# A hybrid attention and state-space layer on eight cores: the opening laid out anew

**Profile.** One profiled execution on the slowest core, in us unless ns is written; L12 is line 12 of the kernel. 1 busy time (PEld: TensorE's weight loads), 2 busy tenths in 40 slices (PEclk: granted clock), 3 DMA queues, 4 the chain that ended last, 5 costly groups with the idle time before them and its releaser, 6 DMA issues.

```text
span 466.0 us, 6040 instructions; the slowest of 8 cores (459.9 to 466.0 us)
## 1 busy us (share of the span) xinstructions
PE 442.0 (95%) x2365; PEld 370.3 (79%) x2365; DVE 290.9 (62%) x338; ACT 247.0 (53%) x348; POOL 219.7 (47%) x99
## 2 busy tenths in 40 slices
PE   4899999997999999999999999999999999998987
PEld 2799889876888878788888888788888878876765
DVE  1782469678878517736376449574442975798682
ACT  3772745827563624872432725855635374455761
POOL 0425272367366753664445427516556544552204
PEclk8599999998999999999999999999999999999899
DMA  7947252275324722442233415123253652157781
GB/s 189 347 163 213 103 152 76 66 198 171 109 91 135 227 90 92 122 149 91 91 135 136 135 47 176 59 82 105 83 176 133 211 198 91 45 185 273 242 276 63
DMA packets 18652, 66.73 MB, mean 143 GB/s; under 512 B 2080, under 2 KB 2368, under 8 KB 18624
## 3 DMA queue, kind: packets, MB, share of 16 engines
q1 hardware_dynamic: 18288, 65.74, 43.6%
q10 hardware_dynamic: 336, 0.61, 0.4%
HBM read 65.80 MB, written 0.54 MB: 142 GB/s over the span
## 4 chain that ended last, share of the span: by engine, by line
PE 79%; DVE 6%; DMA 5%; ACT 4%; issue 3%; POOL 3%; SPq 0%; ACTq 0%; DVEq 0%
PE F L966 43%; PE O L973 14%; PE F L973 6%; PE R L980 5%; PE R L1069 4%; POOL sb_w_split L364 3%; DMA sb_dec<-cs_d 2%; DMA sb_early<-x 2%; PE R L1018 2%; PE O L1053 2%; DMA sb_w_stage<-w_units 1%; PE R L1078 1%; DVE sb_X L364 1%; ACT sb_w_split L474 1%; PE R L1076 1%
## 5 line engine op out<-in xcount | busy, mean ns | idle before, releaser
L364 POOL TENSOR_TENSOR sb_w_split<-sb_w_stage,sb_w_split 128x1024 fp32r<-128x1024 f32 x79 | 196.2, 2497 | 198.2 <-ACT sb_w_split L474 198.1
L966 PE MATMUL F<-sb_X,sb_w_split 128*128 128x512 f32 (+1 forms) x1056 | 228.2, 373 | 0.3 <-POOL sb_w_split L364 0.3
L966 PEld LDWEIGHTS F<-sb_X,sb_w_split 128*128 128x128 f32 x1056 | 186.0, 190 | 34.8 <-POOL sb_w_split L364 1.4
L474 ACT ACTIVATE sb_w_split<-sb_w_stage 128x1024 fp32r<-128x1024 f32 x85 | 89.5, 1058 | 117.4 <-PE F L966 59.6
L706 DVE SCALAR_TENSOR_TENSOR sb_cv<-F,sb_cst,sb_cv 128x1023 f32<-128x1023 f32 (+2 forms) x60 | 76.8, 1281 | 57.6 <-ACT sb_cv L546 56.2
L973 PE MATMUL O<-sb_w_split,sb_X 128*128 128x512 f32 x318 | 81.8, 402 | 0.0
L973 PEld LDWEIGHTS O<-sb_w_split,sb_X 128*128 128x128 f32 x318 | 58.9, 192 | 11.8 <-issue 0.2
L814 DVE TENSOR_TENSOR sb_xd<-sb_cv,sb_xd 128x896 fp32r<-128x896 f32 x16 | 32.5, 2032 | 0.6
L556 ACT ACTIVATE sb_cv<-sb_cv,sb_cst 128x1024 f32<-128x1024 f32 x16 | 18.4, 1151 | 21.1 <-DVE sb_cv L706 21.1
L546 ACT ACTIVATE sb_cv<-F,sb_cst 128x1024 f32<-128x1024 f32 x20 | 22.0, 1102 | 11.4 <-PE F L966 11.4
L803 DVE TENSOR_TENSOR sb_cv<-R,sb_ddt 128x512 f32<-128x512 f32 x16 | 11.0, 687 | 24.1 <-PE R L980 24.1
(11 more groups left out here) (213 smaller groups left out, 461.6 us busy)
## 6 DMA issues: line engine op xcount, KB each, us to landing
sb_w_stage<-w_units SPq DMA_DIRECT2D x92, 512.0 KB, 3.6
sb_kv<-w_units SPq DMA_DIRECT2D x6, 512.0 KB, 4.9
sb_ga<-w_units SPq DMA_DIRECT2D x6, 512.0 KB, 5.7
sb_early<-x SPq DMA_DIRECT2D x4, 512.0 KB, 10.7
sb_dec<-cs_d SPq DMA_DIRECT2D x4, 512.0 KB, 5.1
sb_cv<-x SPq DMA_DIRECT2D x3, 512.0 KB, 14.5
sb_dec<-x SPq DMA_DIRECT2D x2, 512.0 KB, 17.8
sb_early<-c_w SPq DMA_DIRECT2D x2, 512.0 KB, 7.8
```

The source lines that it names most:

```text
L364: return eng.tensor_tensor(weights(w, 1), raw_weights(w), weights(w, 0).bitcast(f32), ALU.subtract)
L474: nc.scalar.activation(weights(w, 0), raw_weights(w), ACT.Copy).then_inc(w_high, 1)
L966: last = nc.tensor.matmul(bank, weights(w, wp)[:, k * P:(k + 1) * P], X[:, xp, k, tokens], start=(k == 0 and wp == 0 and xp == 0), stop=(k ...
```

**Starting point.**

| | us |
|---|---|
| median of 3 runs | 467.73 (467.68 to 468.7) |
| the profiled execution's own time | 468.01 |
| its span on the slowest core (core 6) | 466.0 |
| TensorE busy | 442.0 (95%) |
| VectorE, ScalarE, GpSimd busy | 290.9, 247.0, 219.7 |

**Computes.**

```python
def rms_norm(x, gain):
    xf = x.astype(jnp.float32)
    y = xf * lax.rsqrt(jnp.mean(xf * xf, axis=-1, keepdims=True) + EPS)
    return (y * gain.astype(jnp.float32)).astype(x.dtype)
...
        h = rms_norm(x, norm_gain[i])
        proj = h @ w_in[i].astype(h.dtype)
        q, k, v, z_a, z_s, xbc, dt_raw, gate_pre = jnp.split(proj, offsets, axis=-1)
        o_a = window_attention(q, k, v, q_norm_gain[i], k_norm_gain[i], attn_sinks[i])
        branch_a = (o_a * jax.nn.silu(z_a)) @ w_attn_proj[i].astype(h.dtype)
        y_s = ssd_mixer(xbc, dt_raw, conv_w[i], conv_b[i], dt_bias[i], a_log[i], d_skip[i])
        y_s = rms_norm(y_s * jax.nn.silu(z_s), ssd_norm_gain[i])
        branch_b = y_s @ w_ssd_proj[i].astype(h.dtype)
        ...
        merged = g_a * branch_a + g_b * branch_b
        x = x + merged @ w_out[i].astype(h.dtype)
```

**Modification.** The norm weight is loaded as one row; TensorE spreads it over 128 partitions by two matmuls with a row of ones into two banks of F, the first two tiles are normed from there, and ScalarE copies it to SBUF for the others. The first two tiles go through norm, transposes and split in halves of the channels, with semaphores that count halves, and the projection piece over them waits for the last half only at its middle. The 14 warming matmuls of 64 stationary columns over zeros become full-size ones over ones: 3 ahead of the spread, 3 behind it, 2 after the first tile's transposes and 4 after the second's. The lists have another order: the first weight unit is loaded third and copied ahead of the third tile's square, and A0 and A1 alternate in another order of quarters. (`x_parts`, `low` through the vector list and `on_vector` allow for more than the lists now use: no unit stands in `VECTOR_START`.)

```diff
@@ -45,7 +45,7 @@
 
 TAIL_STAGE, TAIL_SPLIT = 2, NK // 2
 TAIL_AHEAD = 1
-WARM_UP = 14
+WARM_UP = (3, 3)
 
 CONST_COLS = [("ident", P), ("tri", P), ("later", P), ("ones", P), ("conv_w", 24 * 4), ("conv_b", 24), ("ssd_gain", XS),
               ("d_skip", NHS), ("dt_bias", NHS), ("a_log", NHS), ("sinks", NH), ("cos", 2 * HD), ("sin", 2 * HD),
@@ -91,7 +91,7 @@
 
 
 STEPS = """
-XT0 XT1 XT2 A0z XT3 A1z XT4 A0y XT5 A1y XT6 XT7 A0x A1x A0w CONV0 SILU0 DT CONV1 A1w own own own DTT own
+XT0 W2 XT1 W4 A0z XT2 XT3 A1z XT4 A1y XT5 A0y XT6 A0x XT7 A1x A0w CONV0 SILU0 DT CONV1 A1w own own own DTT own
 A2a C0 TR0 C1 C2 KPREP C3 CCONV CS LOADGA SILU1 A2b CST CSILU own CONV2 own own TR1 CSB0 SILU2 own DECMIN0
 A3a A3b TR2 CONV3 own own CB0 DECEXP0 own own DECMUL0 ST0 SILU3
 A4a QSQ TR3 own A4b CONV4 QPREP own own SILU4 KT own
@@ -110,17 +110,20 @@
 A17a LOADGB SILU16 DECMIN3 CB3 YT2 A17b TR16 DECEXP3 own YSQ2 CONV17 SILU17 own
 A18a A18b DECMUL3 CONV18 SILU18
 A19a TR17 own CONV19 A19b own ST6 SILU19 TR18 ssd0 TR19 ssd0 ssd0 ssd0 ssd0 own own own ST7 own GATEB Y3 ssd0 LOADX YT3
-ssd1 ssd1 YSQ3 ssd1 ssd1 RMS MERGE0 ssd0 ssd0 ssd1 MERGE1 ssd1 MT0 ssd1 ssd1 out1 out0 MT1 out1 out0 out0 out1 out0 out1
+ssd1 ssd1 YSQ3 ssd1 ssd1 RMS MERGE0 ssd0 ssd0 ssd1 MERGE1 ssd1 MT0 ssd1 ssd1 out1 out0 MT1 out1 out0 out0 out1 out0
+out1
 """
 
 
 
-LOADS_START = "x0 x1 x2 w0 x3 w1 x4 w2 x5 x6 x7"
-
-SCALAR_START = "root0 root1 x0 root2 w0 x1 root3 w1 root4 x2 x3 root5 dt root6 root7 w2 x4 x5 w3 x6 x7"
-
-VECTOR_START = "norm0 norm1 x0 norm2 x1 norm3 norm4 x2 x3 norm5 norm6 norm7 x4 x5 x6 x7"
+LOADS_START = "x0 x1 w0 x2 x3 w1 x4 x5 w2 x6 x7"
+
+SCALAR_START = "root0 root1 x0 w0 gain x1 root2 root3 w1 x2 x3 root4 root5 x4 root6 root7 x5 dt x6 x7 w2 w3"
+
+VECTOR_START = "norm0 norm1 x0 x1 norm2 norm3 x2 x3 norm4 norm5 norm6 x4 x5 norm7 x6 x7"
 UNITS_START = SCALAR_START.count("w")
+GAIN_FROM_BANK = 2
+HALF_TILES = 2
 
 
 def words(text):
@@ -217,7 +220,7 @@
 
 def on_vector(w):
 
-    return w - TAIL in VECTOR_UNITS
+    return w - TAIL in VECTOR_UNITS or f"w{w}" in VECTOR_START.split()
 
 
 def rests(w, vector):
@@ -298,6 +301,9 @@
         c_w = [early[:, 0], early[:, 1], za[:], ga[:]]
         dt_split = oT[:, 0]
         dt_chan = zs
+        warm = flat(oT[:, 1])
+        gain_row, ones_row = za[0:1, :], ga[0:1, 0:P]
+        gain_bank = F[:, 2:4, :]
         c_raw = early[:, 2, 0:GROUPS * C_TOK].rearrange("p (g t) -> p g t", t=C_TOK)
         csT = yt[0:NHS, 0:P]
         gb = flat(dec[:, 0])
@@ -316,6 +322,7 @@
         x_in = sems(*[f"x_in{i}" for i in range(NT)])
         csb_in = sems("csb_in0", "csb_in1")
         c_in = sems(*[f"c_in{n}" for n in range(GROUPS)])
+        warm_set, gain_spread, gain_copied, ones_set = sems("warm_set", "gain_spread", "gain_copied", "ones_set")
         (ident_in, consts_in, gain_in, dtw_in, bias_in, gb_in, xres_in, cs_stored, out_stored) = sems(
             "ident_in", "consts_in", "gain_in", "dtw_in", "bias_in", "gb_in", "xres_in", "cs_stored", "out_stored")
 
@@ -374,6 +381,14 @@
         def x_banks(i):
 
             return (R, O)[i % 2][:, :, :]
+
+        def x_parts(i):
+
+            return [(0, 1), (1, 1)] if i < HALF_TILES else [(0, 2)]
+
+        def x_chunks(i, part, b, n):
+
+            return X[:, part, 4 * b:4 * (b + n), (OWN - i) * P:(OWN - i + 1) * P]
 
         block = root.enter_context(nc.Block())
 
@@ -398,7 +413,7 @@
             sp.dma_start(cst[:, P:], a["consts"][:, P:]).then_inc(consts_in, 16)
             for w in range(STAGE, STAGE + SPLIT):
                 load_w(w)
-            sp.wait_ge(xt_done, 2)
+            sp.wait_ge(xt_done, 4)
             for n in range(GROUPS):
                 sp.dma_start(c_w[n], a["c_w"][n]).then_inc(c_in[n], 16)
             for s in SCHEDULE:
@@ -409,7 +424,7 @@
                     g = s[1]
                     if g == 0:
                         sp.wait_ge(cs_stored, 16)
-                        sp.wait_ge(xt_done, NT)
+                        sp.wait_ge(xt_done, 2 * NT)
                     elif g >= 2:
                         sp.wait_ge(y_done, g - 1)
                     sp.dma_start(dec[:, g % 2], cs_d[HG * g:HG * g + HG, :].partition_broadcast(P)).then_inc(csb_in[g % 2], 16)
@@ -436,11 +451,12 @@
 
             nc.gpsimd.memset(dt_split[:, :, 2 * NHS:].bitcast(f32), 0.0).then_inc(dtw_zero, 1)
             for w in range(UNITS_START - 1):
-                low(w)
+                if not on_vector(w):
+                    low(w)
             pool.wait_ge(dtw_hi, 1)
             nc.gpsimd.tensor_tensor(dt_split[:, :, NHS:2 * NHS], dt_w, dt_split[:, :, 0:NHS].bitcast(f32), ALU.subtract).then_inc(dtw_lo, 1)
             low(UNITS_START - 1)
-            pool.wait_ge(x_lo, 2)
+            pool.wait_ge(x_lo, 4)
             nc.gpsimd.tensor_tensor(x_last, X[:, 0, :, T - C_TOK:].bitcast(f32), X[:, 1, :, T - C_TOK:].bitcast(f32), ALU.add).then_inc(x_last_ready, 1)
 
             pool.wait_ge(consts_in, 16)
@@ -476,14 +492,14 @@
             def copy_bank(dst, src, b):
                 nc.scalar.activation(dst, src, ACT.Copy).then_inc(bank_taken[b], 1)
 
-            act.dma_start(gain, a["norm_gain"].rearrange("a n -> (a n)").partition_broadcast(P)).then_inc(gain_in, 16)
+            act.dma_start(gain_row, a["norm_gain"]).then_inc(gain_in, 16)
             act.dma_start(cst[:, 0:P], a["consts"][:, 0:P]).then_inc(ident_in, 16)
 
             def x_high(i):
-                act.wait_ge(xt_done, i + 1)
-                t = OWN - i
-                nc.scalar.activation(X[:, 0, :, t * P:(t + 1) * P], x_banks(i).rearrange("p b (k t) -> p (b k) t", t=P),
-                                     ACT.Copy).then_inc(x_hi, 1)
+                for b, n in x_parts(i):
+                    act.wait_ge(xt_done, 2 * i + b + n)
+                    nc.scalar.activation(x_chunks(i, 0, b, n), x_banks(i)[:, b:b + n].rearrange("p b (k t) -> p (b k) t", t=P),
+                                         ACT.Copy).then_inc(x_hi, n)
 
             act.wait_ge(eps_set, 1)
             nc.scalar.activation(ssx[:, 1, 0:1], eps[:], ACT.Sqrt)
@@ -497,8 +513,12 @@
                 act.wait_ge(dtw_in, 16)
                 nc.scalar.activation(dt_split[:, :, 0:NHS], dt_w, ACT.Copy).then_inc(dtw_hi, 1)
 
+            def copy_gain():
+                act.wait_ge(xn_ready, 2 * GAIN_FROM_BANK)
+                nc.scalar.activation(gain, flat(gain_bank), ACT.Copy).then_inc(gain_copied, 1)
+
             for kind, *n in words(SCALAR_START):
-                {"root": x_root, "x": x_high, "w": high, "dt": dt_high}[kind](*n)
+                {"root": x_root, "x": x_high, "w": high, "dt": dt_high, "gain": copy_gain}[kind](*n)
 
             for s in SCHEDULE:
                 kind = s[0]
@@ -678,20 +698,30 @@
                 split_low(nc.vector, w).then_inc(w_low_dve, 1)
 
             def x_low(i):
-                dve.wait_ge(x_hi, i + 1)
-                to = slice((OWN - i) * P, (OWN - i + 1) * P)
-                nc.vector.tensor_tensor(X[:, 1, :, to], x_banks(i).rearrange("p b (k t) -> p (b k) t", t=P),
-                                        X[:, 0, :, to].bitcast(f32), ALU.subtract).then_inc(x_lo, 1)
-
+                for b, n in x_parts(i):
+                    dve.wait_ge(x_hi, 2 * i + b + n)
+                    nc.vector.tensor_tensor(x_chunks(i, 1, b, n), x_banks(i)[:, b:b + n].rearrange("p b (k t) -> p (b k) t", t=P),
+                                            x_chunks(i, 0, b, n).bitcast(f32), ALU.subtract).then_inc(x_lo, n)
+
+            nc.vector.memset(ones_row, 1.0).then_inc(ones_set, 1)
+            nc.vector.memset(warm[:, 0:P + HALF].bitcast(f32), 1.0).then_inc(warm_set, 1)
             nc.vector.memset(eps[:], EPS).then_inc(eps_set, 1)
-            dve.wait_ge(gain_in, 16)
             def x_norm(i):
                 dve.wait_ge(x_rt, i + 1)
                 link(nc.vector.reciprocal(ssx[:, 1, i:i + 1], ssx[:, 0, i:i + 1]))
-                nc.vector.scalar_tensor_tensor(x_rows[i], x_rows[i], ssx[:, 1, i:i + 1], gain, ALU.mult, ALU.mult).then_inc(xn_ready, 1)
+                by = gain
+                if i < GAIN_FROM_BANK:
+                    by = flat(gain_bank)
+                    dve.wait_ge(gain_spread, 1)
+                elif i == GAIN_FROM_BANK:
+                    dve.wait_ge(gain_copied, 1)
+                for b, n in x_parts(i):
+                    at = slice(b * HALF, (b + n) * HALF)
+                    nc.vector.scalar_tensor_tensor(x_rows[i][:, at], x_rows[i][:, at], ssx[:, 1, i:i + 1], by[:, at],
+                                                   ALU.mult, ALU.mult).then_inc(xn_ready, n)
 
             for kind, n in words(VECTOR_START):
-                (x_norm if kind == "norm" else x_low)(n)
+                {"norm": x_norm, "x": x_low, "w": low}[kind](n)
 
             def heads(ap, n):
 
@@ -959,9 +989,11 @@
                     if uses_before(s, b):
                         pe.wait_ge(bank_taken[b], uses_before(s, b))
 
```

(36 more changed lines are left out.)

**After the run.** New time over old: 0.9912, so faster.

The kernel after takes 0.9912 of the time before (95% interval 0.9883 to 0.9940), which is 4.1 us of 468.27 (2.8 to 5.5 by the interval); it is faster. That puts it at 464.2 us, where 463.5 was forecast. The profiled span went from 466.0 to 461.7 us. Some executions were disturbed by a lower clock on one die and are left out of every ratio; the profile of one experiment (whole tiles) is of such an execution, and of it only cores 0 to 3, on the other die, are read.

What follows compares the result with a forecast made beforehand. The prediction took a load, ScalarE and GpSimd chain to bound the opening, with TensorE gapless behind it. Savings of 2.0, 2.2 and 1.7 us make 5.9, less 1.7 given back, net 4.2: 463.5 us, range 461.4 to 466.4.

Steps and rivals of the forecast that it cites:

- the step that failed: Opening loads: removing the 512 KB norm-weight broadcast saves 1.6 to 3.8 us of transfer; 2.0 us taken off second tile's landing.
- What bounds the opening: Before the first projection piece at 19.53 us: a chain of tile loads, ScalarE work and GpSimd's 2.73 us subtraction.
- The second tile earlier by 2.0 us: Second tile's landing, which ended ScalarE's wait at 10.77 us: 2.0 us earlier without the norm weight's broadcast load.
- The chain shorter by 2.2 us behind it: ScalarE's opening work: earlier first-unit copy saves about 1.5 squares of 1.06 us, halves one square; 2.2 us taken.
- The clock, 1.7 us: First projection piece: if new warming matmuls hold the clock, its 24 matmuls save 1.7 us from 4.56.
- Given back, 1.7 us: Before the second piece: TensorE newly waits 1.7 us, its unit copied after four roots and norm-weight copy, then GpSimd's 2.7.
- The net term, 4.2 us: Whole opening: first piece ends about 5.9 us earlier, less 1.7 us of new waiting, leaves 4.2 us.

**Why the prediction was right, and the step that failed.**

**The main cause.** The opening is one chain of loads, norms, transposes and splits, and the change shortened it by 3.61 us: the dt product, the first work of TensorE that needs every tile, starts at 42.07 us instead of 45.68. All behind it follows at the old rhythm (3.66 us of lead at 107.8 us, 4.3 us at the end of the profiled span, 4.1 us by the ratio of the timed runs, 2.8 to 5.5 by its interval). The link without which nothing is left is the 512 KB broadcast load of the norm weight. With it put back, as an extra load with all else new, the kernel took 0.9995 of the time before. But its removal isn't sufficient: the norm weight's part without the new order, halves and warming gave 0.9998.

**What bounds the opening.** The prediction named the chain from the first tiles' loads through ScalarE and GpSimd to the first projection piece, and TensorE busy without a gap behind it. That holds: nearly all of the lead at the dt product is still there at the end.

**The second tile earlier by 2.0 us.** The prediction took this off its landing for the broadcast that is gone. It landed at 8.46 us instead of 10.77, so 2.3.

**The chain shorter by 2.2 us behind it.** The prediction gave this to the earlier copy of the first weight unit and to the halves. Its own count, one and a half squares of 1.06 us and one more, makes 2.65 and not 2.2. From the second tile's landing to the first piece it was 19.53 - 10.77 = 8.8 us and is 14.82 - 8.46 = 6.4, so 2.4. With the four lists in their old order the kernel took 2.4 us more than with the new, but that holds a fall of the clock too: on the two cores where the clock stayed at 1.00 the dt product started 1.0 us later. With whole tiles the kernel took 1.8 us more, and the first piece started 1.2 to 2.1 us later on the four cores that were read.

**The clock, 1.7 us.** The prediction gave this to warming that holds the clock for the first piece. From the first piece's start to the work behind it took 2.98 us instead of 4.56, so 1.6. The granted clock stood at 0.50 (1.2 GHz) in the kernel before from 10 to 22 us, after TensorE had idled between its warming and the first transposes; in the kernel after it read 1.00 (2.4 GHz) throughout, and the matmuls ran at the full pace from some point between 11.4 and 12.6 us on. With the old kind of warming in the new kernel, and none behind the first transposes, it fell to 0.50 after 2.8 us of idling, and the dt product started 1.85 us later (1.4 on the average of the cores); the timed difference, 0.5 us, is too small for its interval to settle.

**Given back, 1.7 us.** The prediction gave this to a new wait of TensorE ahead of the second piece. The second piece waits 1.06 us for GpSimd's subtraction of the second unit, the cause that was foreseen. The third tile's transposes, 0.9 us, which stood ahead of the first piece and now stand behind it, were not counted. Together with slower starts of the pieces it came to 2.7 us: 6.3 us of lead at the end of the first piece, 3.6 at the dt product. The net term, 4.2 us, was thus 0.6 too large for the opening. That the timed runs gave 4.1 is partly luck: the parts won were 0.4 too small, the part given back 1.0 too small, and the interval reaches from 2.8 to 5.5.

**The step that failed: what the load costs.** The prediction counted the broadcast as transfer only, 2.0 us off the tiles' landing, and treated the terms as parts that add. Put back into the new kernel, the load cost 3.7 us of the opening, though the second tile landed only 0.9 us later. The 64 KB identity, which every transpose needs, stood behind it on ScalarE's queue and landed at 12.40 us instead of about 8.7. Issued behind the identity, the same load cost 1.8 us. So 1.9 us are queue place and 1.8 transfer on the slowest cores (2.4 and 1.4 on the average of the eight; the timed runs give 1.5 and 2.4). The prediction had not looked at the identity at all. In the kernel before it landed at about 11.1 us, 0.1 us ahead of the normed first tile, so there it hardly showed; in the new kernel, with earlier tiles and the load put back, it is what the transposes wait for. And the terms don't add: put back or undone one at a time, the load, the lists and the halves cost 3.9, 2.4 and 1.8 us by the timed runs, 8.1 together for a gain of 4.1; alone, the norm weight's part brought nothing that shows.

**What to carry to other kernels.**

In an opening, list for the first matmul every operand it waits for, the small ones too, and look at what stands ahead of each on its queue: the place of a 64 KB constant behind a 512 KB broadcast cost about as much (1.5 to 2.4 us) as the broadcast's transfer. Take an early speed-up only as far as the next link is ready: an order of work that puts the third tile ahead of the first product gave 2.4 of the 4.1 us back, and with whole tiles and the old warming all of it. Look at what takes the place of the load: here the spread by TensorE took 3.75 us, and on four of the eight cores the first norm waited for it, up to 1.3 us, and not for its tile. Judge such a change by one mark behind the opening (here the first product over all tiles), since the marks within it moved by 6.3 us for a gain of 3.6.

**What was not expected of the hardware.**

The norm of a tile by VectorE (two inputs in SBUF) took 1.28 us alone, but 2.46 us when it started at 14.81 while GpSimd's subtraction ran (13.85 to 16.19 us), in the kernel with the norm weight's part alone; in the new order GpSimd was done with the first unit before it. The Trainium skill, "SBUF — State Buffer", section "SBUF: two separate sides", has VectorE with two SBUF inputs and GpSimd share a pair of ports as an exclusive lock; waiting until 16.19 and then 1.28 us would be 2.66, so the row agrees roughly. It goes the other way too: in the kernel after, GpSimd's subtraction of the second unit started 0.63 us before such a norm ended and took 2.86 us, where that of the first unit, beside no such norm, took 2.38. So about 0.5 us of TensorE's wait of 1.06 us before the second piece may come from this sharing; no run moved the norm to show it.

The granted clock read 1.00 in the kernel after from the start, yet its warming matmuls took 1.20 us for two at 10.4 us and 1.18 us for four at 12.6. So a granted clock of 1.00 ahead of the first change in the record did not mean a full pace here; the matmuls' own times show the pace.
